# Moving the fourth product of a seven-product matrix unit to the unit's own end

## The chip, the cores and the metric

One NeuronCore of a Trainium2 chip runs the whole program. Its engines each run their own instructions in order and meet only at semaphores: TensorE (PE in the profile, with its weight loads as PEld), VectorE (DVE), ScalarE (ACT), GpSimd (POOL) and SyncE (SP), which issues the loads. The metric is the device time of one execution in microseconds.

## The reference, cut to what matters

Two layers, each a mixer (retention and stick-breaking attention) followed by an MLP; only the MLP is touched:

```python
for l in range(DEPTH):                                   # 2 layers, D_MODEL 1024, SEQ 512, D_FF 4096
    x = x + gate1 * _mixer(h, ...)
    h2 = _modulate(_rmsnorm(x, norm_mlp_g[l]), shift2, scale2)
    u = jnp.square(jax.nn.relu(h2 @ w_up[l]))            # 512 x 1024 @ 1024 x 4096
    x = x + gate2 * (u @ w_down[l])                      # 512 x 4096 @ 4096 x 1024
```

Everything is float32.

## The kernel before, in words

Activations lie transposed: channels on partitions in eight tiles of 128, the 512 tokens along the free axis. A float32 operand is split into a high part (rounded) and a low part (the rest), and each product is three matmuls, hi·hi, hi·lo and lo·hi. ScalarE makes the high part of the weights (`w_hi`, `wx_hi`), GpSimd or VectorE subtracts to get the low part (`w_lo`, `wx_lo`).

The MLP runs in four quarters f = 0 to 3 of D_FF. A quarter has four up units (j = 0 to 3, 256 columns of `w_up` each) and four down units (j = 4 to 7). 11 of a layer's 32 units are **plain units**: in the usual one two `half_unit`s, each with eight tiles k of three 128x512 matmuls into one bank of `proj`. The other 21 are **seven-product units**: up units of f = 1 to 3, and down units 5, 6 and 7 of f = 0 to 2. They use a Strassen-Winograd scheme on 2x2 blocks: seven half-size products instead of eight. A product (`half_product`, line 1568) is twelve 128x256 matmuls. Products 1, 6, 7 and 4 accumulate one after the other in one PSUM bank, the chain bank `att[:, q % 2]` of unit q, and between them the chain's value is taken out:

- after 1, ScalarE copies it (line 1007, `first_copied`), and only then may product 6 be added;
- after 6, ScalarE copies it (line 1022, `sixth_copied`), and only then may product 7 be added;
- after 7, VectorE's `join_22` (line 2287) adds the copied fifth product to it into the bank's other half, and only then may product 4 be added.

Products 5 and 3 accumulate in a second bank (`FIFTH`; its value after 5 is copied in line 1011), product 2 goes to a third (`FIRST_TILE`), and `joined_11` and `joined_12` (lines 2346 and 2350) add the copies to them. Products 5, 6 and 3 take their weights from `wx`; 1, 2, 7 and 4 from `w`. The weight blocks that aren't plain columns are sums: VectorE makes them a unit ahead in `sum_weights_13` (line 2222, into the buffer `third`, for product 7; line 2223, in place, for product 5) and `sum_weights_24` (lines 2230 and 2233, for 6 and 3; its low part is `low_sums`, line 2239). ScalarE's `seven_split` and GpSimd's `seven_low` turn all this into high and low parts, step by step, for the next unit while the present one runs (ScalarE's calls of it are `ahead`).

PE's order in unit q is 1, 5, then product 4 **of the unit before**, then 6, 3, 2, 7. A unit's fourth product is thus made in the next unit; for up unit 3 it is put between tiles k = 1 and k = 2 of the plain down unit 4. Two products lie between any two steps of a chain.

After an up unit its two 128x512 tiles of u are finished on ScalarE and VectorE: relu of the first tile (line 1030, needs products 2 and 3 joined), its square (`square_first`, line 2275), copies (`high_u`, lines 976 and 977), the low part (`low_u`, line 2245); the second tile needs product 4 and goes through `relu_second` (line 983), `square_second` (line 2281), `high_u`, `low_u`. For f < 3 VectorE also makes sums of the tiles for the down units (`sum_tu`, line 2262). The plain down unit 4 reads these tiles in the order k = 0 to 7 and waits for each (`u_split`); k = 6 and 7 come from up unit 3. After a down unit the tiles are added to x (`add_tile`, line 2313).

SP loads 1 MB of weights for each unit, two buffers deep, when the low parts of the unit two before are made.

Of the kernel before, what the change touches and what calls it, by code (L numbers as in the profile page):

```python
# [13 lines left out]
KT = D // P  # L14
# [24 lines left out]
MLP = MIX + 4  # L39
# [101 lines left out]
def hybrid_trunk(nc, x, c, norm_mix_g, w_in, w_ret_out, w_sb_out, w_mix_out, norm_mlp_g,  # L141
# [7 lines left out]
    with ctx:  # L149
# [327 lines left out]
        def _(pool):  # L477
# [23 lines left out]
            def seven_low(layer, unit):  # L501

                s = unit % 2
                q = seven(layer, *divmod(unit - MLP, 8))
                second = raw_block(s)[:, A21, :, :]
                pool.wait_ge(seven_hi, 5 * q + 1)
                for k in range(0, KT, 2):
                    ins = pool.tensor_tensor(w_lo[:, 2 * s, k:k + 2, :], w_raw[:, s, k:k + 2, 0:P],  # L508
                                             w_hi[:, 2 * s, k:k + 2, :], ALU.subtract)
                ins.then_inc(seven_lo, 1)  # L510
                pool.wait_ge(seven_hi, 5 * q + 2)
                for i in range(0, PAIRS, 2):
                    ins = pool.tensor_tensor(w_lo[:, 2 * s + 1, 2 * i:2 * i + 4:2, :], third[:, i:i + 2, :],  # L513
                                             w_hi[:, 2 * s + 1, 2 * i:2 * i + 4:2, :], ALU.subtract)
                ins.then_inc(seven_lo, 1)
                pool.wait_ge(seven_hi, 5 * q + 3)
                for i in range(0, PAIRS, 2):
                    ins = pool.tensor_tensor(wx_lo[:, 0, i:i + 2, :], second[:, i:i + 2, :],
                                             wx_hi[:, 0, i:i + 2, :], ALU.subtract)
                ins.then_inc(seven_lo, 1)  # L520
                pool.wait_ge(seven_hi, 5 * q + 4)
                pool.wait_ge(sums_made, 4 * q + 4)
                for k in range(1, KT, 4):
                    ins = pool.tensor_tensor(w_lo[:, 2 * s + 1, k:k + 3:2, :], w_raw[:, s, k:k + 3:2, P:2 * P],
                                             w_hi[:, 2 * s + 1, k:k + 3:2, :], ALU.subtract)
                ins.then_inc(lo_ready, 4)
# [18 lines left out]
        def _(act):  # L545
# [51 lines left out]
            def seven_split(layer, f, j, which):  # L597

                s, slot = j % 2, 2 * (j % 2)
                q = seven(layer, f, j)  # L600
                if which == 0:
                    act.wait_ge(raw_in[s], 16 * (layer * LAYER_PAIRS + 4 * f + (MLP + j) // 2 + 1))
                    ins = act.activation(w_hi[:, slot, :, :], w_raw[:, s, :, 0:P], ACT.Copy)  # L603
                elif which == 1:
                    act.wait_ge(sums_made, 4 * q + 1)
                    ins = act.activation(w_hi[:, slot + 1, 0:KT:2, :], third, ACT.Copy)  # L606
                elif which == 2:
                    act.wait_ge(sums_made, 4 * q + 2)
                    ins = act.activation(wx_hi[:, 0, :, :], raw_block(s)[:, A21, :, :], ACT.Copy)
                elif which == 3:  # L610
                    act.wait_ge(sums_made, 4 * q + 4)
                    ins = act.activation(wx_hi[:, 1:3, :, :], sums_24(j), ACT.Copy)
                else:
                    ins = act.activation(w_hi[:, slot + 1, 1:KT:2, :], w_raw[:, s, 1:KT:2, P:2 * P], ACT.Copy)
                ins.then_inc(seven_hi, 1)
# [134 lines left out]
            for layer in range(DEPTH):  # L750
# [234 lines left out]
                def seven_unit(pair, f, j):  # L985
# [11 lines left out]
                    if after_seven:  # L997
                        act.wait_ge(made[7], q)
                    else:
                        products(pair, MLP + DOWN, 1)  # L1000
                    ahead(0)
                    if after_up:
                        high_u(f, 2 * j - 2)
                    act.wait_ge(made[1], q + 1)
                    if q > 0:
                        act.wait_ge(joined_11, q)
                    act.activation(relu_t[:, 0, 0:HALF], chain_bank(q), ACT.Copy).then_inc(first_copied, 1)
                    act.wait_ge(made[5], q + 1)
                    if q > 0:
                        act.wait_ge(joined_22, q)  # L1010
                    act.activation(fifth, FIFTH, ACT.Copy).then_inc(fifth_copied, 1)
                    ahead(1)
                    ahead(2)
                    if after_up:
                        relu_second(q - 1)
                    elif after_seven:
                        act.wait_ge(made[4], q)
                    ahead(4)
# [3 lines left out]
                    act.activation(relu_t[:, 0, HALF:SEQ], chain_bank(q), ACT.Copy).then_inc(sixth_copied, 1)  # L1022
                    if after_up:
                        high_u(f, 2 * j - 1)
# [30 lines left out]
                def down(pair, f):  # L1055

                    q = seven(layer, f, DOWN + 1)
                    if f > 0:
                        high_u(f, KT - 2)
                        act.wait_ge(made[7], q)  # L1060
                        seven_split(layer, f, DOWN + 1, 0)
# [15 lines left out]
                def last_down(pair, f):  # L1077
                    q = seven(layer, f, DOWN - 1)
                    high_u(f, KT - 2)
                    act.wait_ge(made[7], q + 1)  # L1080
                    split_weights(pair, MLP + DOWN + 1, 0)
# [31 lines left out]
        def _(pe):  # L1113
# [301 lines left out]
            for layer in range(DEPTH):  # L1415
# [189 lines left out]

                def fourth(pair, f, j):

                    q, s = seven(layer, f, j), j % 2
                    wait_t(f, j, T4)
                    pe.wait_ge(lo_ready, 8 * pair + 4 * (MLP + j) + 4 + LO_CREDIT)  # L1610
                    pe.wait_ge(joined_22, q + 1)
                    half_product(4, wide, in_slot(2 * s + 1, 1), t_block(j < DOWN, T4), chain_bank(q), False, True)

                def seven_unit(pair, f, j):
# [15 lines left out]
                    wait_t(f, j, T1)  # L1630
                    pe.wait_ge(seven_lo, 3 * q + 3)
                    if q > 0:
                        pe.wait_ge(joined_12, q)
                    half_product(5, wx, in_extra(0), t_block(up, T1), FIFTH, True, False)
                    if j == 0:
                        fourth(pair - 4, f - 1, DOWN + 3)
                    elif j != DOWN + 1:
                        fourth(pair, f, j - 1)
                    wait_t(f, j, T2)
# [3 lines left out]
                    pe.wait_ge(fifth_copied, q + 1)  # L1643
                    half_product(3, wx, in_extra(2), block_of(up, 1, 1), FIFTH, False, True)
                    if j == 0:
                        tile_read(f - 1, DOWN + 3, 0)
# [4 lines left out]
                    half_product(2, wide, in_slot(2 * s, 1), block_of(up, 1, 0), FIRST_TILE[:, 0:HALF], True, True)  # L1651
                    wait_t(f, j, T3)
                    pe.wait_ge(sixth_copied, q + 1)
                    half_product(7, wide, in_slot(2 * s + 1, 0), t_block(up, T3), chain_bank(q), False, False)

                def quarter(pair, f):
# [7 lines left out]
                    for m in range(4 if f < QUARTERS - 1 else 2 if layer < DEPTH - 1 else 3):  # L1664
# [3 lines left out]
                        for half in range(2):  # L1668
                            begins = m == half == 0
                            half_unit(pair, MLP + DOWN + m, half, y_hi, y_lo,  # L1670
                                      (lambda k: pe.wait_ge(u_split, KT * (4 * layer + f) + k + 1)) if begins else None,
                                      (lambda: fourth(pair, f, DOWN - 1)) if begins and f > 0 else None, 2)

# [23 lines left out]
        def _(dve):  # L1697
# [281 lines left out]
            for layer in range(DEPTH):  # L1979
# [236 lines left out]
                def sum_weights_13(f, j):  # L2216
# [3 lines left out]
                    if q > 0:  # L2220
                        dve.wait_ge(seven_lo, 3 * q - 1)
                    dve.tensor_tensor(third, block[:, A11, :, :], block[:, A21, :, :], ALU.subtract).then_inc(sums_made, 1)
# [93 lines left out]
                def seven_unit(f, j):  # L2316
# [8 lines left out]
                    elif after_down:  # L2325
                        add_tile(*before, 0)
                    if j != DOWN + 1:
                        join_22(q - 1)
                    if before_seven:
                        sum_weights_13(nf, nj)  # L2330
                        sum_weights_24(nf, nj)
                    if after_up:
                        first_of_u(*before)
                        square_second(*before)
                        second_of_u(*before)
                    elif after_down:
                        add_tile(*before, 1)
                    if j == DOWN + 1:
                        low_tu(f, T4)
                    if f == 0 and j >= DOWN + 2:  # L2340
                        low_t(j - DOWN - 1)
# [37 lines left out]
                def down(pair, f):  # L2379
                    if f > 0:  # L2380
                        square_first(f, 3)
                        join_22(seven(layer, f, 3))
                        sum_weights_13(f, DOWN + 1)
# [14 lines left out]
                def last_down(pair, f):  # L2398
                    square_first(f, 3)
                    join_22(seven(layer, f, 3))  # L2400
                    first_of_u(f, 3)
# [60 lines left out]
```

## Time and profile before

| | us |
|---|---|
| median of 3 runs | 2267.39 |
| the profiled execution, its time | 2267.97 |
| its span, first to last instruction | 2266.1 |
| PE busy in the span | 2243.7 |
| DVE / ACT / POOL busy | 1421.7 / 1065.8 / 1294.5 |
| granted TensorE clock, mean | 0.999 |

The profiled execution took 1.9 us more than its span, and 0.6 us more than the median. A busy PE means only that matmuls lie in it: matmuls overlap, and the ends shown are modelled, so how dense they are is read from their starts. The six stretches of seven-product units lie at 864 to 1099 us (layer 0) and 1976 to 2210 us (layer 1), each with a plain unit behind it.

### The profile page before, as it was taken

What the parts mean: (1) busy time and instruction counts of PE and PEld (TensorE: products, weight loads), DVE (VectorE), ACT (ScalarE), POOL (GpSimd) and SP (SyncE); (2) the same over time, 40 slices, a digit from 0 to 9 for tenths busy, and PEclk for the clock granted to TensorE, in tenths of its full rate; (3) what the DMA queues carried; (4) which work ended last, traced back from release to release, by engine and by line L of the source; (5) the groups of instructions that cost most, each with busy time, mean ns of one, the idle gap of its engine ahead of it and who ended that gap; (6) DMA issues with size and microseconds to landing.
All of it is one profiled execution on the core that took longest, in us unless ns stands there. A gap on an engine that the chain in (4) does not pass through costs nothing.

```text
span 2266.1 us, 32935 instructions
## 1 busy us (share of the span) xinstructions
PE 2243.7 (99%) x13072; PEld 1940.6 (86%) x13072; DVE 1421.7 (63%) x1967; ACT 1065.8 (47%) x1463; POOL 1294.5 (57%) x1574
## 2 busy tenths in 40 slices
PE   7999999999999999999999999999999999999999
PEld 5888888888888889999988888888888789899998
DVE  5776668546663369878576767441666524798873
ACT  4332233256676265655433323232666843655652
POOL 4554554544454568878655455454444444798783
PEclk9999999999999999999999999999999999999999
DMA  9444544322222322333334544222222222233232
GB/s 304 138 153 150 167 138 149 131 75 75 75 75 82 105 76 93 112 110 96 122 118 152 167 129 155 79 93 92 76 75 71 71 88 89 85 115 100 95 111 75
DMA packets 242106, 252.81 MB, mean 112 GB/s; under 512 B 3984, under 2 KB 237600, under 8 KB 241952
## 3 DMA queue, kind: packets, MB, share of 16 engines
q1 hardware_dynamic: 240272, 247.00, 33.4%
q10 hardware_dynamic: 1680, 3.70, 0.5%
q8 instruction: 104, 1.70, 0.3%
q14 instruction: 50, 0.41, 0.1%
HBM read 248.59 MB, written 2.10 MB: 111 GB/s over the span
## 4 chain that ended last, share of the span: by engine, by line
PE 94%; POOL 2%; DVE 2%; ACT 1%; DMA 1%; issue 1%; SPq 0%; DVEq 0%; ACTq 0%
PE proj L1245 45%; PE att L1568 17%; PE proj L1268 5%; PE proj L1302 4%; PE att L1285 4%; PE proj L1285 4%; PE att L1458 2%; PE att L1508 2%; PE att L1333 2%; PE proj L1333 2%; PE att L1518 1%; PE att L1496 1%; PE att L1440 1%; PE proj L1407 1%; PE att L1471 1%; POOL w_lo L508 1%
## 5 line engine op out<-in xcount | busy, mean ns | idle before, releaser
L539 POOL TENSOR_TENSOR w_lo<-w_raw,w_hi 128x256 fp32r<-128x256 f32 x1136 | 918.6, 842 | 857.0 <-ACT w_hi L585 718.9
L1245 PE MATMUL proj<-h_hi,w_hi 128*128 128x512 f32 x1024 | 405.5, 396 | 0.0
L1245 PE MATMUL proj<-h_hi,w_lo 128*128 128x512 f32 x1024 | 399.3, 390 | 0.0
L1245 PE MATMUL proj<-h_lo,w_hi 128*128 128x512 f32 x1024 | 398.8, 389 | 0.0
L585 ACT ACTIVATE w_hi<-w_raw 128x1024 fp32r<-128x1024 f32 (+1 forms) x264 | 266.0, 1016 | 229.0 <-PE proj L1245 103.8
L1245 PEld LDWEIGHTS proj<-h_hi,w_lo 128*128 128x128 f32 x1024 | 192.2, 188 | 41.0
L1245 PEld LDWEIGHTS proj<-h_hi,w_hi 128*128 128x128 f32 x1024 | 192.3, 188 | 40.3 <-issue 1.6
L1245 PEld LDWEIGHTS proj<-h_lo,w_hi 128*128 128x128 f32 x1024 | 192.6, 188 | 37.8
L508 POOL TENSOR_TENSOR w_lo<-w_raw,w_hi 128x256 fp32r<-128x256 f32 x168 | 164.4, 1009 | 72.4 <-ACT w_hi L603 72.4
L1245 PE MATMUL proj<-y_hi,w_hi 128*128 128x512 f32 x496 | 193.1, 389 | 0.0
L1245 PE MATMUL proj<-y_lo,w_hi 128*128 128x512 f32 x496 | 193.1, 389 | 0.0
L1245 PE MATMUL proj<-y_hi,w_lo 128*128 128x512 f32 x496 | 192.9, 389 | 0.0
L1739 DVE SCALAR_TENSOR_TENSOR slab<-slab,c_act 128x256 f32<-128x256 f32 x280 | 175.3, 626 | 9.9
L594 ACT ACTIVATE w_hi<-w_raw 128x512 fp32r<-128x512 f32 x64 | 37.0, 625 | 200.2 <-PE proj L1285 131.6
L1245 PEld LDWEIGHTS proj<-y_hi,w_lo 128*128 128x128 f32 x496 | 93.1, 188 | 19.3
L1245 PEld LDWEIGHTS proj<-y_hi,w_hi 128*128 128x128 f32 x496 | 93.1, 188 | 19.0
L1245 PEld LDWEIGHTS proj<-y_lo,w_hi 128*128 128x128 f32 x496 | 93.2, 188 | 19.0
L2103 DVE TENSOR_TENSOR_SCAN slab<-slab,work 128x1280 f32<-128x1280 f32 x32 | 91.4, 2857 | 1.1
L2101 DVE SCALAR_TENSOR_TENSOR work<-att,work 128x1280 f32<-128x1280 f32 x32 | 47.6, 1488 | 60.9 <-ACT work L866 60.9
L2111 DVE TENSOR_TENSOR work<-att,slab 128x1280 f32<-128x1280 f32 x32 | 47.7, 1492 | 51.4 <-PE att L1508 51.4
L829 ACT ACTIVATE work<-proj 128x512 f32<-128x512 f32 x32 | 19.1, 598 | 122.4 <-PE proj L1245 122.4
L513 POOL TENSOR_TENSOR w_lo<-decay_t,w_hi 128x256 fp32r<-128x256 f32 x84 | 72.9, 888 | 1.3 <-ACT w_hi L606 1.3
(376 smaller groups left out, 5944.9 us busy)
## 6 DMA issues: line engine op xcount, KB each, us to landing
w_raw<-in_w_in SPq DMA_DIRECT2D x88, 1024.0 KB, 5.1
slab<-in_w_ada SPq DMA_DIRECT2D x42, 1024.0 KB, 6.3
w_raw<-in_w_up SPq DMA_DIRECT2D x32, 1024.0 KB, 5.4
w_raw<-in_w_down SPq DMA_DIRECT2D x32, 1024.0 KB, 5.1
w_raw<-in_w_ret_out SPq DMA_DIRECT2D x16, 1024.0 KB, 5.2
w_raw<-in_w_sb_out SPq DMA_DIRECT2D x8, 1024.0 KB, 5.0
w_raw<-in_w_mix_out SPq DMA_DIRECT2D x8, 1024.0 KB, 5.1
ya<-in_x SPq DMA_DIRECT2D x1, 2048.0 KB, 7.9
```

The source lines that it names most:

```text
L508: ins = pool.tensor_tensor(w_lo[:, 2 * s, k:k + 2, :], w_raw[:, s, k:k + 2, 0:P], w_hi[:, 2 * s, k:k + 2, :], ALU.subtract)
L513: ins = pool.tensor_tensor(w_lo[:, 2 * s + 1, 2 * i:2 * i + 4:2, :], third[:, i:i + 2, :], w_hi[:, 2 * s + 1, 2 * i:2 * i + 4:2, :], ALU.s ...
L539: ins = pool.tensor_tensor(w_lo[:, slot, k:k + 2, :], w_raw[:, s, k:k + 2, P * j:P * (j + 1)], w_hi[:, slot, k:k + 2, :], ALU.subtract)
L585: ins = act.activation(w_hi[:, 2 * s + j, ks, :], w_raw[:, s, ks, P * j:P * (j + 1)], ACT.Copy)
L1245: last = pe.matmul(proj[:, j, :], w[:, slot, k, :], a[:, k, :], start=k == 0 and n == 0, stop=k == KT - 1 and n == 2)
L1268: last = pe.matmul(first_bank if j == 0 and first_bank is not None else proj[:, j, :], w[:, slot, k, :], a[:, k, :], start=k == 0 and n == ...
L1285: last = pe.matmul(v_of(t).rearrange("p (a n) -> p a n", a=4), a[:, k, t * P:(t + 1) * P], w[:, :, k, :], start=k == 0 and n == 0, stop=k ...
L1302: last = pe.matmul(proj[:, t // 2, UNIT * (t % 2):UNIT * (t % 2 + 1)].rearrange("p (a n) -> p a n", a=2), a[:, k, t * P:(t + 1) * P], w[:, ...
L1333: last = pe.matmul(dst, w[:, slot, k, :], a[:, k, HALVES[t]], start=k == 0 and i == 0, stop=k == KT - 1 and i == 2)
L1568: last = pe.matmul(bank, w[b][at(i)], rows[a](i), start=begins and i == j == 0, stop=ends and i == PAIRS - 1 and j == 2, skip_group_check= ...
L1739: ins = dve.scalar_tensor_tensor(acc, raw[:, k, :], c_act[:, k:k + 1], acc, ALU.mult, ALU.add)
L2103: own.link(dve.tensor_tensor_scan(logits[:, a, ::-1], carry_t[:, ::-1], terms[:, a, ::-1], 0.0, ALU.mult, ALU.add))
```

## The change

Product 4 is made in its own unit, at its end, and PE's order becomes 1, 5, 6, 3, 7, 2, 4: one product stands between the steps of the chain where there were two. Nothing is added to or taken from the computation; all orders and waits follow the new place:

- VectorE: `join_22` of unit q moves from the start of the next unit's work into unit q's own, ahead of `second_of_u` (low part and sums of the second tile of the unit before). `sum_weights_24` moves behind `square_second`. The subtraction into `third` waits for all of GpSimd's three steps on that unit and not for two.
- ScalarE: in an up unit the copy of product 1 goes ahead of `high_u` of the first tile; the splits `ahead(1)`, `ahead(2)` and `ahead(4)` go behind the copy of product 6. The first split of the next weights waits for product 2, not 7.
- ScalarE and GpSimd: the block for product 5 (s1) is split before the block for product 7 (s3, `third`), so product 5 waits for two of GpSimd's steps and product 7 for the third.

```diff
 # PE, seven_unit
-                    pe.wait_ge(seven_lo, 3 * q + 3)
+                    pe.wait_ge(seven_lo, 3 * q + 2)
                     half_product(5, wx, in_extra(0), t_block(up, T1), FIFTH, True, False)
-                    if j == 0:
-                        fourth(pair - 4, f - 1, DOWN + 3)
-                    elif j != DOWN + 1:
-                        fourth(pair, f, j - 1)
...
                     half_product(3, wx, in_extra(2), block_of(up, 1, 1), FIFTH, False, True)
+                    pe.wait_ge(sixth_copied, q + 1)
+                    pe.wait_ge(seven_lo, 3 * q + 3)
+                    half_product(7, wide, in_slot(2 * s + 1, 0), t_block(up, T3), chain_bank(q), False, False)
...
                     half_product(2, wide, in_slot(2 * s, 1), block_of(up, 1, 0), FIRST_TILE[:, 0:HALF], True, True)
-                    half_product(7, ...)
+                    pe.wait_ge(lo_ready, 8 * pair + 4 * (MLP + j) + 4 + LO_CREDIT)
+                    pe.wait_ge(joined_22, q + 1)
+                    half_product(4, wide, in_slot(2 * s + 1, 1), t_block(up, T4), chain_bank(q), False, True)
 # ACT, seven_unit
                     ahead(0)
-                    if after_up:
-                        high_u(f, 2 * j - 2)
                     act.wait_ge(made[1], q + 1)
+                    if after_up:
+                        act.wait_ge(u_ready, KT * (4 * layer + f) + 2 * j - 1)
                     act.activation(relu_t[:, 0, 0:HALF], chain_bank(q), ACT.Copy).then_inc(first_copied, 1)
+                    if after_up:
+                        high_u(f, 2 * j - 2)
...
-                    ahead(1)
-                    ahead(2)
                     if after_up:
                         relu_second(q - 1)
                     act.wait_ge(made[6], q + 1)
                     act.activation(relu_t[:, 0, HALF:SEQ], chain_bank(q), ACT.Copy).then_inc(sixth_copied, 1)
+                    ahead(1)
+                    ahead(2)
+                    ahead(4)
 # DVE, seven_unit and sum_weights_13
-                        dve.wait_ge(seven_lo, 3 * q - 1)
+                        dve.wait_ge(seven_lo, 3 * q)
...
-                    if j != DOWN + 1:
-                        join_22(q - 1)
                     if before_seven:
                         sum_weights_13(nf, nj)
-                        sum_weights_24(nf, nj)
                     if after_up:
                         first_of_u(*before)
                         square_second(*before)
-                        second_of_u(*before)
+                    if before_seven:
+                        sum_weights_24(nf, nj)
+                    join_22(q)
+                    if after_up:
+                        second_of_u(*before)
```

## Rows read from the trace of the kernel before

**Rows 1.** The page: busy time of each engine, its share of the span, instructions.
```profile
PE 2243.7 (99%) x13072; PEld 1940.6 (86%) x13072; DVE 1421.7 (63%) x1967; ACT 1065.8 (47%) x1463; POOL 1294.5 (57%) x1574
```

**Rows 2.** Timeline of PE: start, duration, instruction, idle time before it and releaser.
```profile
865.64 0.28 PE L1568 MATMUL att<-y_hi,w_lo 128*128 128x256 f32 x1
866.20 0.36 PE L1568 MATMUL att<-h_hi,wx_hi 128*128 128x256 f32 x1 [0.28 <-POOL wx_lo L518]
...
904.79 0.28 PE L1568 MATMUL att<-h_hi,w_hi 128*128 128x256 f32 x1
...
936.22 0.39 PE L1245 MATMUL proj<-y_hi,w_lo 128*128 128x512 f32 x1
936.50 0.35 PE L1568 MATMUL att<-t_hi,w_hi 128*128 128x256 f32 x1
```

**Rows 3.** Windows, line 1568 alone: stretch, its length, busy PE (matmuls), PEld, clock, DMA.
```profile
864.33:935.06 70.73, 69.84 (x576) 69.24 (x575) 1.00 0.33 105
947.55:1016.95 69.40, 69.33 (x576) 69.11 (x575) 1.00 0.33 107
...
sum 418.65, PE 416.85 PEld 414.93; mean PE 69.48 PEld 69.15
```

**Rows 4.** PE's waits: engine, line, releaser, us in total, times, longest.
```profile
PE att L1568 <- POOL wx_lo L518: 1.0, 3, 0.4
```

**Rows 5.** Timeline of ACT from up unit 3 of f = 1 into plain unit 4.
```profile
934.70 0.60 ACT L1030 ACTIVATE work<-att 128x512 f32<-128x512 f32 x1 [2.88 <-DVE att L2350]
936.06 0.39 ACT L976 ACTIVATE work<-att 128x256 f32<-128x256 f32 x1 [0.76 <-DVE att L2275]
936.34 0.59 ACT L977 ACTIVATE y_hi<-att 128x512 fp32r<-128x512 f32 x1
936.82 1.06 ACT L603 ACTIVATE w_hi<-w_raw 128x1024 fp32r<-128x1024 f32 x1
938.21 0.60 ACT L983 ACTIVATE work<-att 128x512 f32<-128x512 f32 x1 [0.33 <-PE att L1568]
939.57 0.60 ACT L977 ACTIVATE y_hi<-att 128x512 fp32r<-128x512 f32 x1 [0.76 <-DVE att L2281]
```

**Rows 6.** Timeline of DVE over the same stretch.
```profile
931.85 0.69 DVE L2245 TENSOR_TENSOR y_lo<-att,y_hi 128x512 fp32r<-128x512 f32 x1 [1.02 <-ACT y_hi L977]
...
933.82 0.43 DVE L2346 TENSOR_TENSOR att<-work,att 128x256 f32<-128x256 f32 x1 [0.29 <-PE att L1568]
934.16 0.42 DVE L2350 TENSOR_TENSOR att<-work,att 128x256 f32<-128x256 f32 x1
935.33 0.70 DVE L2275 TENSOR_TENSOR att<-work,att 128x512 f32<-128x512 f32 x1 [0.74 <-ACT work L1030]
935.93 0.42 DVE L2287 TENSOR_TENSOR att<-ada_rows,att 128x256 f32<-128x256 f32 x1
...
938.84 0.70 DVE L2281 TENSOR_TENSOR att<-work,att 128x512 f32<-128x512 f32 x1 [0.36 <-ACT work L983]
940.20 0.69 DVE L2245 TENSOR_TENSOR y_lo<-att,y_hi 128x512 fp32r<-128x512 f32 x1 [0.67 <-ACT y_hi L977]
```

**Rows 7.** Timeline of PE in plain unit 4: tile 2 starts, tile 7 starts.
```profile
938.01 0.40 PE L1245 MATMUL proj<-y_hi,w_hi 128*128 128x512 f32 x1
...
941.43 0.39 PE L1245 MATMUL proj<-y_hi,w_hi 128*128 128x512 f32 x1
```

**Rows 8.** Timeline of DVE in up unit j = 1 of f = 1, layer 0.
```profile
905.36 0.69 DVE L2275 TENSOR_TENSOR att<-work,att 128x512 f32<-128x512 f32 x1
...
911.29 0.69 DVE L2281 TENSOR_TENSOR att<-work,att 128x512 f32<-128x512 f32 x1
912.65 0.69 DVE L2245 TENSOR_TENSOR y_lo<-att,y_hi 128x512 fp32r<-128x512 f32 x1 [0.66 <-ACT y_hi L977]
...
916.04 0.69 DVE L2275 TENSOR_TENSOR att<-work,att 128x512 f32<-128x512 f32 x1
```

**Rows 9.** Line 2222 alone: shortest, median and longest of 42, in ns.
```profile
L2222 DVE TENSOR_TENSOR decay_t<-w_raw x42: 682/1077/3778, 852.4 to 2191.2; 128x512 f32<-128x512 f32 x42
```

More of the change, by code:

```diff
@@ L512, in seven_low @@
                 for i in range(0, PAIRS, 2):
-                    ins = pool.tensor_tensor(w_lo[:, 2 * s + 1, 2 * i:2 * i + 4:2, :], third[:, i:i + 2, :],
-                                             w_hi[:, 2 * s + 1, 2 * i:2 * i + 4:2, :], ALU.subtract)
+                    ins = pool.tensor_tensor(wx_lo[:, 0, i:i + 2, :], second[:, i:i + 2, :],
+                                             wx_hi[:, 0, i:i + 2, :], ALU.subtract)
                 ins.then_inc(seven_lo, 1)
@@ L517, in seven_low @@
                 for i in range(0, PAIRS, 2):
-                    ins = pool.tensor_tensor(wx_lo[:, 0, i:i + 2, :], second[:, i:i + 2, :],
-                                             wx_hi[:, 0, i:i + 2, :], ALU.subtract)
+                    ins = pool.tensor_tensor(w_lo[:, 2 * s + 1, 2 * i:2 * i + 4:2, :], third[:, i:i + 2, :],
+                                             w_hi[:, 2 * s + 1, 2 * i:2 * i + 4:2, :], ALU.subtract)
                 ins.then_inc(seven_lo, 1)
@@ L604, in seven_split @@
                 elif which == 1:
-                    act.wait_ge(sums_made, 4 * q + 1)
-                    ins = act.activation(w_hi[:, slot + 1, 0:KT:2, :], third, ACT.Copy)
-                elif which == 2:
                     act.wait_ge(sums_made, 4 * q + 2)
                     ins = act.activation(wx_hi[:, 0, :, :], raw_block(s)[:, A21, :, :], ACT.Copy)
+                elif which == 2:
+                    ins = act.activation(w_hi[:, slot + 1, 0:KT:2, :], third, ACT.Copy)
                 elif which == 3:
@@ L997, in seven_unit @@
                     if after_seven:
-                        act.wait_ge(made[7], q)
+                        act.wait_ge(made[2], q)
                     else:
@@ L1011, in seven_unit @@
                     act.activation(fifth, FIFTH, ACT.Copy).then_inc(fifth_copied, 1)
-                    ahead(1)
-                    ahead(2)
                     if after_up:
                         relu_second(q - 1)
-                    elif after_seven:
-                        act.wait_ge(made[4], q)
-                    ahead(4)
                     act.wait_ge(made[6], q + 1)
@@ L1022, in seven_unit @@
                     act.activation(relu_t[:, 0, HALF:SEQ], chain_bank(q), ACT.Copy).then_inc(sixth_copied, 1)
+                    ahead(1)
+                    ahead(2)
+                    if after_seven:
+                        act.wait_ge(made[4], q)
+                    ahead(4)
                     if after_up:
@@ L1059, in down @@
                         high_u(f, KT - 2)
-                        act.wait_ge(made[7], q)
+                        act.wait_ge(made[2], q)
                         seven_split(layer, f, DOWN + 1, 0)
@@ L1079, in last_down @@
                     high_u(f, KT - 2)
-                    act.wait_ge(made[7], q + 1)
+                    act.wait_ge(made[2], q + 1)
                     split_weights(pair, MLP + DOWN + 1, 0)
@@ L1604, in wait_t @@
                         pe.wait_ge(t_ready, 4 * layer + which + 1)
[L1606 to L1612, printed above, removed]
                 def seven_unit(pair, f, j):
@@ L1644, in seven_unit @@
                     half_product(3, wx, in_extra(2), block_of(up, 1, 1), FIFTH, False, True)
+                    wait_t(f, j, T3)
+                    pe.wait_ge(sixth_copied, q + 1)
+                    pe.wait_ge(seven_lo, 3 * q + 3)
+                    half_product(7, wide, in_slot(2 * s + 1, 0), t_block(up, T3), chain_bank(q), False, False)
                     if j == 0:
@@ L1651, in seven_unit @@
                     half_product(2, wide, in_slot(2 * s, 1), block_of(up, 1, 0), FIRST_TILE[:, 0:HALF], True, True)
-                    wait_t(f, j, T3)
-                    pe.wait_ge(sixth_copied, q + 1)
-                    half_product(7, wide, in_slot(2 * s + 1, 0), t_block(up, T3), chain_bank(q), False, False)
+                    wait_t(f, j, T4)
+                    pe.wait_ge(lo_ready, 8 * pair + 4 * (MLP + j) + 4 + LO_CREDIT)
+                    pe.wait_ge(joined_22, q + 1)
+                    half_product(4, wide, in_slot(2 * s + 1, 1), t_block(up, T4), chain_bank(q), False, True)
                 def quarter(pair, f):
@@ L1670, in quarter @@
                             half_unit(pair, MLP + DOWN + m, half, y_hi, y_lo,
-                                      (lambda k: pe.wait_ge(u_split, KT * (4 * layer + f) + k + 1)) if begins else None,
-                                      (lambda: fourth(pair, f, DOWN - 1)) if begins and f > 0 else None, 2)
+                                      (lambda k: pe.wait_ge(u_split, KT * (4 * layer + f) + k + 1)) if begins else None)
                 for f in range(QUARTERS - 1):
@@ L2381, in down @@
                         square_first(f, 3)
-                        join_22(seven(layer, f, 3))
                         sum_weights_13(f, DOWN + 1)
@@ L2399, in last_down @@
                     square_first(f, 3)
-                    join_22(seven(layer, f, 3))
                     first_of_u(f, 3)
```

## The prediction

> **What bounds the kernel now.** First the page: PE is busy 99% of the span [rows 1], so time is won or lost only where PE's matmuls stand further apart than they must. A busy share can't show that, so I read their starts. In the seven-product stretches the matmuls of 128x256 start 0.12 us apart: the last of a product 1 starts at 865.64 us, and the next would follow at 865.76; it starts at 866.20, because product 5 waited for GpSimd [rows 2]. (The waits view counts three such waits and 1.0 us for them [rows 4]; it measures from the modelled ends of matmuls, so starts tell more.) A product of twelve is 1.44 us, a unit of seven 10.08 us. Then the windows view over the six stretches: each holds 576 matmuls, which at 0.12 us are 69.12 us; the six last 418.65 us together instead of 414.72 [rows 3]. So **3.93 us** is all that waiting costs there, 1.61 us of it in the first stretch (70.73 us) and 0.28 us in the second (69.40 us). Whatever the change does to waits, it can't give back much more than this.
>
> Next the timelines of DVE and ACT, to see how late each step may be before PE feels it. Two delays are wanted: a product of twelve is reported done 1.64 us after its first matmul starts (the inserted product 4 starts at 936.50 [rows 2], its reader on ACT at 938.21 [rows 5]: 1.71 us, of which 0.07 is explained below), and PE starts 0.15 us after the operation that it waited for ends (line 2287 ends at 936.35 [rows 6], PE at 936.50).
>
> **What the change removes.** The number of matmuls stays the same.
>
> - Waits inside the stretches. Product 5 of the first two seven-product units in f = 0 waits for `wx_lo`, the last but one of GpSimd's steps; with s1 ahead of s3 that step comes one earlier, and two instructions on GpSimd are more than the wait of 0.44 us. The remaining waits are those of the deferred product 4 for `join_22`, which stood on DVE behind the work of the following unit; it now comes 1.6 us after product 7 and has product 2 to hide under. I take all 3.93 us as removed.
> - The six insertions of product 4 into a plain unit (f = 1 to 3, two layers). It starts 0.28 us after the matmul before it [rows 2], where the fifteen matmuls of tiles 2 to 6 take 3.42 us or 0.23 each [rows 7]; and it lasts from 936.50 to 938.01 us [rows 2, 7], 1.51 instead of 1.44 us. That is 0.12 us each, **0.7 us** for six.
>
> Sum: 4.6 us back.
>
> **What it adds, in the steady units.** I lay out the new order from the start of a unit's product 1: 5 at 1.44, 6 at 2.88, 3 at 4.32, 7 at 5.76, 2 at 7.20, 4 at 8.64 us. Each copy has one product to hide under. Product 1 is done at 1.64, a copy of 128x256 takes 0.39 (line 976, of that size [rows 5]), PE may start 0.15 later, at 2.18; product 6 is due at 2.88. The other two steps are alike (the join takes 0.42 [rows 6]). Cover 0.7 us, cost nothing, as long as ACT and DVE are there in time.
>
> ACT comes to the first copy only after `square_first` of the unit before has read the buffer. With 0.69 for that square [rows 8], 0.05 to pass on, 0.39 for the copy and 0.15, the square must start by 1.60 us into the unit. Before, it started at 905.36 in a unit begun at 904.79, so at 0.57, and a unit later (10.08 us on) at 1.17 [rows 2, 8]. After: DVE needs, from that square to the end of `square_second` at 911.98, 6.62 us with a `join_22` in it that takes 0.33 of its time (as one join follows another by 0.34 [rows 6]), so 6.29; then, from the low part at 912.65 to the next unit's square at 916.04, 3.39 [rows 8]. The new join can't start before product 7 is done, at 5.76 + 1.64 = 7.40; the next square then starts 0.33 + 3.39 later, at 11.12, which is **1.04 us** into the next unit. From there the 6.29 end at 7.33, before 7.40: it repeats. So the square stays 0.56 us inside its limit, and product 4 finds its join at 7.40 + 0.42 + 0.15 = 7.97, due 8.64. Cost nothing; but DVE's work, 6.29 + 0.33 + 3.39 = 10.01 us, fills a unit of 10.08, so this cover is thin and it is my slower rival. In down units DVE has no tile of u to finish, and more room. ACT's splits come later in a unit and GpSimd's steps with them, but product 1 of the next unit needs only the first split, which isn't delayed. SP's loads hang on the end of GpSimd's steps and move by under 1 us against a unit of 10 us. The longer wait for `third` puts DVE back by under 1 us at the first seven-product unit of f = 0, where product 4 still has about 0.5 us over by this arithmetic. None of these can gain, as PE didn't wait for them; I take 0 and put 0 to 1 us for the two layers into the range.
>
> **What it adds, at the end of an up quarter.** Here cover is lost. Before, product 4 of up unit 3 ran after tiles 0 and 1 of the plain unit, so the tiles of u had 1.44 us more. Now the plain unit starts at 10.08 after product 1 of unit 3, and its tile 7 is due after seven tiles of three matmuls at 0.228 (3.42 us for five tiles [rows 7]): 4.79 us, at **14.87**. Who makes it? The chain goes through ACT and DVE, each step from its row:
>
> - `join_22` on DVE at 7.40 (+0.33); then `second_of_u`, which before lay well ahead: low part and three sums, from 931.85 until the last ends at 933.53 (0.29 idle before the join at 933.82); DVE's next starts some 0.1 before such an end (935.93 against 936.03), so 1.60 us [rows 6]. So `joined_11` starts at 9.33 and not at 8.84 when product 2 is done.
> - `joined_12` 0.34 later (9.67), relu of the first tile 0.54 after that (934.16 to 934.70): 10.21. Square +0.63 (935.33): 10.84. Copy for the sums +0.73 (936.06): 11.57; high part +0.28: 11.85; split of the next weights +0.48 (936.82): 12.33 [rows 5, 6].
> - The split takes 1.06, and ACT's next starts 0.11 before its end, as the split itself did after the high part: relu of the second tile at 13.28. Before, this relu waited 0.33 us for PE's product 4, after the split [rows 5]; now product 4 is done at 10.28, and the split alone stands in front.
> - Square +0.63 (938.84): 13.91; high part +0.73 (939.57): 14.64; low part +0.63 (940.20): 15.27, its end 0.69 later, PE 0.15 later: 16.11 [rows 5, 6].
>
> So tile 7 waits 16.11 - 14.87 = **1.24 us** in f = 1 and 2, four times. In f = 3 there are no sums (the joins start at 8.84, 0.49 earlier) and no copy for them (0.28 earlier): 0.47 us, twice. Sum 4 x 1.24 + 2 x 0.47 = **5.9 us**. Tile 6 has its low part by 13.4 and is due at 14.19: no wait. Nothing downstream wins it back, as PE is dense there.
>
> **The sum.** -4.6 + 5.9 = +1.3 us on the profiled execution's 2267.97: 2269.3. That execution is 0.6 us above the median, so for the median I say **2268.6 us**. A measurement tells some 2% here (45 us) from no change; this is far inside.
>
> **The rivals.**
>
> 1. *The waits go, and none comes* (chance 0.17): tile 7 is in time, because the steps overlap more than their rows apart suggest. It would take 1.2 us off a chain of ten steps. 2267.4 - 4.6 = 2262.8 us. For it: before, the low part ended at 940.89 and tile 7 started at 941.43, without a wait [rows 6, 7]. Against: the chain can't start before product 2 is done, and the insertion gave it 1.44 us.
> 2. *DVE falls behind in the up units* (chance 0.14), the slower side. Place: product 6 of the up units 1 to 3, 18 of them. It decides when the square starts later than 1.60 us into a unit. One mechanism can do that: the subtraction into `third`, of two operands in SBUF, meets GpSimd's subtractions. It takes 0.68 us at best, 1.08 in the middle and 3.78 at worst [rows 9]. A worst one makes DVE 2.7 us late, 2.1 of it beyond the cover of 0.56. If that came in every third of the 18 units: 6 x 2.1 = 13 us, 2281 us; in all of them 38 us, 2306 us. Against: only one of 42 took as long.
>    The Trainium skill (SBUF — State Buffer, "SBUF: two separate sides") says that a VectorE instruction with two SBUF inputs and a GpSimd instruction that reads SBUF lock the shared port for the whole instruction, and that the later one blocks fully. The median row agrees with one such block, the longest is more than one; by that rule the move of these instructions against each other is a risk in itself, and the time would be this rival's.
> 3. *The new place changes nothing that counts* (chance 0.07): the old waits turn up at product 4 in its own unit, since `join_22` stays behind DVE's other work (the sums ahead of it), and tile 7 is in time. 2267.4 us.
>
> Forecast 0.62: between 2267 and 2272 us by the ends of its own terms (removed 4 to 4.6; tile 7 waits 0.9 to 1.5 us in f = 1 and 2, 0.3 to 0.8 in f = 3; others 0 to 1).
>
> **Range and chances.** To leave out no more than 2 in 10 it takes in rivals 1 and 3 and the low part of 2: **2262.5 to 2275 us**. Faster by over 2% can't come from 4.6 us: 0.01. Slower by over 2% would take 45 us, more than rival 2's last figure: 0.02. Within 2%: 0.97.
>
> **What would show it.** In the trace after: the six stretches hold 588 matmuls each (49 products, the fourth being inside) and last about 70.56 us (588 x 0.12) to within 0.3 us; the three waits for `wx_lo` are gone; line 2287 starts 7.4 us into each unit; the wait at line 1245 for `y_lo` appears six times with about 1.2 or 0.5 us. Wrong would be: a stretch longer than 71 us (rival 2), or no wait for `y_lo` (rival 1).

## The result, and the profile after

The changed kernel takes 2271.01 us in the median of 20 runs against 2267.06 us before: a ratio of 1.0018, 95% interval 1.0011 to 1.0024. The ratio leaves out one run of each kernel that lay far above the others (9389.69 and 3725.52 us). That is a loss of 4.0 us where 1.3 were forecast, both far inside 2%. The profiled execution took 2270.82 us (before 2267.97), with a span of 2269.1 us (before 2266.1); the two spans are 3.0 us apart, and the account below is made against these.

Lines after the change: `half_product` is line 1569, the plain unit's matmuls 1246, `join_22` 2280, the joins of product 2 and 3 2340 and 2344, `square_first` 2268, `square_second` 2274, `low_u` 2238, `low_t` 2206, the sum into `third` 2215, relu of the first and second tile 1031 and 982, the first split of weights still 603.

First the windows view over the six stretches of the changed kernel (line 1569 alone; columns as in [rows 3]):

```profile
864.07:935.55 71.48, 70.81 (x588) 70.56 (x587) 1.00 0.34 105
947.75:1018.30 70.55, 70.55 (x588) 70.50 (x587) 1.00 0.34 106
...
1976.90:2048.38 71.48, 70.81 (x588) 70.56 (x587) 1.00 0.33 104
...
sum 425.18, PE 423.83 PEld 423.13; mean PE 70.64 PEld 70.52
```

Each stretch now holds 588 matmuls, 70.56 us at 0.12 us each. Four of the six are dense to within 0.01 us; the first of each layer lasts 0.92 us too long. So the 3.93 us of [rows 3] are gone, and 1.8 us that were not forecast have come. (71.48 us is above the 71 us that the prediction gave as the sign of its slower rival; what made it so is shown below.) PE's waits in the changed kernel name what is left; of the rows, these two are new, and the one of [rows 4] is no longer there:

```profile
PE proj L1246 <- DVE y_lo L2238: 4.4, 6, 1.0
...
PE att L1569 <- DVE t_lo L2206: 1.3, 2, 0.7
```

Six waits at the plain unit, for the low part of a tile of u: the forecast loss. Two in the long stretches, for `t_lo`: the one it missed. The timeline of PE at the first of the six:

```profile
940.11 0.39 PE L1246 MATMUL proj<-y_hi,w_lo 128*128 128x512 f32 x1
941.48 0.50 PE L1246 MATMUL proj<-y_hi,w_hi 128*128 128x512 f32 x1 [0.98 <-DVE y_lo L2238]
941.81 0.40 PE L1246 MATMUL proj<-y_lo,w_hi 128*128 128x512 f32 x1
```

Tile 7 starts 1.37 us after the last matmul of tile 6 and the matmul after it another 0.34 later, where 0.23 each is the pace of [rows 7]: 1.14 and 0.11, together 1.25 us lost, forecast 1.24. The three others in f = 1 and 2 cost the same to 0.01 us, the two of f = 3 0.49 us each (forecast 0.47). The chain that it waits for, on DVE and then on ACT, from up unit 3 (begun at 925.47):

```profile
932.87 0.43 DVE L2280 TENSOR_TENSOR att<-ada_rows,att 128x256 f32<-128x256 f32 x1 [2.72 <-PE att L1569]
...
934.80 0.42 DVE L2340 TENSOR_TENSOR att<-work,att 128x256 f32<-128x256 f32 x1
935.13 0.42 DVE L2344 TENSOR_TENSOR att<-work,att 128x256 f32<-128x256 f32 x1
936.30 0.69 DVE L2268 TENSOR_TENSOR att<-work,att 128x512 f32<-128x512 f32 x1 [0.75 <-ACT work L1031]
...
939.37 0.70 DVE L2274 TENSOR_TENSOR att<-work,att 128x512 f32<-128x512 f32 x1 [0.25 <-ACT work L982]
940.73 0.69 DVE L2238 TENSOR_TENSOR y_lo<-att,y_hi 128x512 fp32r<-128x512 f32 x1 [0.66 <-ACT y_hi L976]
```

```profile
937.79 1.06 ACT L603 ACTIVATE w_hi<-w_raw 128x1024 fp32r<-128x1024 f32 x1
938.74 0.60 ACT L982 ACTIVATE work<-att 128x512 f32<-128x512 f32 x1
```

Measured from 925.47, with the forecast in brackets: join 7.40 (7.40), product 2's join 9.33 (9.33), square 10.83 (10.84), split 12.32 (12.33), second relu 13.27 (13.28), low part 15.26 (15.27). In [rows 5] the second relu showed 0.33 us of idle time before it, waiting for PE; here it has none: the split alone holds it.

And the wait that was missed, DVE and then PE in the first up unit of f = 1 (begun at 894.30):

```profile
901.70 0.43 DVE L2280 TENSOR_TENSOR att<-ada_rows,att 128x256 f32<-128x256 f32 x1 [1.52 <-PE att L1569]
902.04 1.68 DVE L2206 TENSOR_TENSOR t_lo<-work,t_hi 128x1024 fp32r<-128x1024 f32 x1
```

```profile
902.82 0.28 PE L1569 MATMUL att<-h_hi,w_lo 128*128 128x256 f32 x1
903.77 0.39 PE L1569 MATMUL att<-t_hi,w_hi 128*128 128x256 f32 x1 [0.67 <-DVE t_lo L2206]
```

Product 4 is due at 902.94. In this unit alone it also needs the low part of the token sum T4, which DVE makes behind `join_22`, from 902.04 to 903.72. DVE had been idle for 1.52 us just before, because `join_22` was waiting for product 7.

The account: 3.93 + 0.7 us are gone, 4 x 1.25 + 2 x 0.49 = 6.0 us come at tile 7, 2 x 0.93 = 1.9 us at T4: +3.2 us, with the spans 3.0 us apart.

### The profile page after: what moved, and what is told of

Read it like the earlier page. It is cut to its first block, busy times and chain, and to the rows that moved or that the text cites. A ratio compares the mean times of both kernels' runs of the same rounds, so it can differ in the third digit from the quotient of the medians.

```text
span 2269.1 us, 32969 instructions
## 1 busy us (share of the span) xinstructions
PE 2242.9 (99%) x13072; PEld 1940.3 (86%) x13072; DVE 1401.4 (62%) x1967; ACT 1058.9 (47%) x1463; POOL 1286.6 (57%) x1574
## 4 chain that ended last, share of the span: by engine, by line
PE 95%; DVE 2%; ACT 1%; issue 0%; DMA 0%; ACTq 0%; SPq 0%; DVEq 0%
PE proj L1246 45%; PE att L1569 18%; PE proj L1269 6%; PE proj L1303 4%; PE att L1286 4%; PE proj L1286 4%; PE att L1459 2%; PE att L1509 2%; PE att L1334 2%; PE proj L1334 2%; PE att L1519 1%; PE att L1497 1%; PE att L1441 1%; PE proj L1408 1%; PE att L1472 1%; PE proj L1174 1%
## 5 line engine op out<-in xcount | busy, mean ns | idle before, releaser
L513 POOL TENSOR_TENSOR wx_lo<-w_raw,wx_hi 128x256 fp32r<-128x256 f32 x84 | 73.7, 897 | 27.2 <-ACT wx_hi L606 27.1
```

## The experiments

Each time stands against the kernel before on the same chip: 2267.26 us for the first four, 2267.18 us for the others. The interval of a ratio is some 2 us either way, as wide as most of the differences between these runs; so a cause is read from each run's trace, and the median only has to fit it.

**e1: T4 ahead of the join.**

```diff
+                    if f == 1 and j == 0:
+                        low_t(T4)
                     join_22(q)
                     if after_up:
                         second_of_u(*before)
                     if f == 0 and j >= DOWN + 2:
                         low_t(j - DOWN - 1)
-                    elif f == 1 and j == 0:
-                        low_t(T4)
```

> The changed kernel with one line moved: in the first up unit of f = 1, VectorE makes the low part of the token sum T4 ahead of join_22 and not behind it. Theory (the extra loss over the forecast is product 4 waiting for this low part, 0.93 us in each layer): both waits at product 4 vanish, the two long stretches fall from 71.48 to 70.56 us, 1.9 us in all, so about 2269.1 us against 2271.0. Rival (VectorE is simply too late there, whatever comes first): join_22 is then late by 1.7 us, product 4 waits as long for it, and the time stays at 2271.

Measured: 2269.09 us, ratio 1.0008 (0.9999 to 1.0017). The long stretches in the windows view, and DVE's timeline in the same unit:

```profile
863.95:934.50 70.55, 70.55 (x588) 70.50 (x587) 1.00 0.33 106
1975.91:2046.46 70.55, 70.55 (x588) 70.50 (x587) 1.00 0.33 105
```

```profile
899.97 1.55 DVE L2206 TENSOR_TENSOR t_lo<-work,t_hi 128x1024 fp32r<-128x1024 f32 x1
901.59 0.43 DVE L2280 TENSOR_TENSOR att<-ada_rows,att 128x256 f32<-128x256 f32 x1
```

The low part now lies in DVE's idle time, and `join_22` starts when product 7 lets it, as before. The theory holds to 0.1 us: the extra loss was an order on DVE, not its load.

**e2: the second relu ahead of the split.**

```diff
-                        act.wait_ge(made[2], q)
-                        seven_split(layer, f, DOWN + 1, 0)
                         relu_second(q - 1)
+                        act.wait_ge(made[2], q)
+                        seven_split(layer, f, DOWN + 1, 0)
```

(and the same in `last_down`)

> The changed kernel with one thing turned round on ScalarE at the end of an up quarter: the relu of the second tile comes ahead of the first split of the next weights. Theory (tile 7 of the plain unit is late because its chain on ScalarE and VectorE is too long, and the split is one link of it): in f = 3 the relu goes 0.95 us earlier and the wait of 0.49 us vanishes; in f = 1 and 2 VectorE's own order (two weight sums, the low part of tile 6 and a token sum ahead of the second square) lets only about 0.3 us of it through, so the four waits fall from 1.25 to about 0.9 us. Sum 2.3 us back: 2268.7. Rival (the chain is bound by VectorE alone): nothing changes, 2271.

Measured: 2268.78 us, ratio 1.0005 (0.9996 to 1.0014). PE's waits, then ACT and DVE at the end of the quarter f = 1:

```profile
PE proj L1246 <- DVE y_lo L2238: 2.6, 4, 0.6
```

```profile
938.31 0.61 ACT L982 ACTIVATE work<-att 128x512 f32<-128x512 f32 x1
938.79 1.07 ACT L603 ACTIVATE w_hi<-w_raw 128x1024 fp32r<-128x1024 f32 x1
```

```profile
939.23 0.41 DVE L2255 TENSOR_TENSOR work<-work,att 128x256 f32<-128x256 f32 x1
939.56 0.69 DVE L2274 TENSOR_TENSOR att<-work,att 128x512 f32<-128x512 f32 x1
```

Six waits have become four: those of f = 3 are gone. In f = 1 and 2 the relu (line 982) ends at 938.92, but the square (line 2274) starts at 939.56, right behind the token sum (line 2255) that stands ahead of it on DVE. So tile 7 still loses 0.91 us there, where it lost 1.25: taking one link off a chain shows the next, 0.3 us behind.

**e3: s1 ahead of s3 alone, on the kernel before.** The orders of GpSimd and ACT and the counts of the diff (product 5 waits for `3 * q + 2`, product 7 for `3 * q + 3`, `third` for `3 * q`); product 4 stays where it was.

> The kernel before with one part of the change alone: s1 is split ahead of s3, so product 5 waits for two of GpSimd's steps and product 7 for the third; VectorE's sum into third waits for all three. Theory (the four waits of product 5 in f = 0 come from GpSimd's order): they vanish, 0.51 + 0.62 + 0.47 + 0.67 = 2.3 us, and nothing else moves: 2264.8 against 2267.1. Rival (the longer wait of the sum into third costs VectorE as much as product 5 wins): 2267.

Measured: 2265.81 us, ratio 0.9994 (0.9986 to 1.0003). The waits of product 5 are gone, but a new one stands behind in each layer. DVE and PE of this run (line 2313 is `add_tile`, line 2287 `join_22`, line 1567 `half_product`):

```profile
874.73 0.73 DVE L2313 SCALAR_TENSOR_TENSOR x_T<-att,mod,x_T 128x512 f32<-128x512 f32 x1
875.39 0.41 DVE L2287 TENSOR_TENSOR att<-ada_rows,att 128x256 f32<-128x256 f32 x1
```

```profile
875.42 0.28 PE L1567 MATMUL att<-h_hi,wx_lo 128*128 128x256 f32 x1
875.95 0.36 PE L1567 MATMUL att<-tu_hi,w_hi 128*128 128x256 f32 x1 [0.25 <-DVE att L2287]
```

The deferred product 4 waits 0.41 us (due at 875.54) for a `join_22` that DVE makes behind additions to x; before, product 4 came 0.6 us later itself, because product 5 had waited that long. By the starts of PE's matmuls such a wait, 0.48 us with the late matmul behind it, came in both layers, and one of 0.48 us that product 4 had in layer 0 before went: 1.8 of the 2.3 us remain. The medians lie 1.5 us apart, which the interval doesn't tell from nothing. Neither theory nor rival was quite right: the loss isn't where the rival had it (the sum into `third`), but a next wait.

**e4: product 4 of unit 3 back between the plain unit's tiles.**

```diff
+                    if j != DOWN - 1:
+                        fourth(pair, f, j)
...
                             half_unit(pair, MLP + DOWN + m, half, y_hi, y_lo,
                                       (lambda k: pe.wait_ge(u_split, KT * (4 * layer + f) + k + 1)) if begins else None,
+                                      (lambda: fourth(pair, f, DOWN - 1)) if begins and f > 0 else None, 2)
```

> The changed kernel with product 4 of up unit 3 alone put back between tiles 1 and 2 of the plain unit. By the words of the prediction (the insertion gave the tiles of u 1.44 us more) the six waits at tile 7 vanish and 6.0 us come back: 2265. By the order of the products (tile 7 is one product closer to product 2, because product 7 now comes before product 2; wherever product 4 stands behind product 2, tile 7 is due at the same time) the waits stay at 1.1 and 0.4 us, shorter only by the 0.12 us that the insertion itself costs: 2271.

Measured: 2270.86 us, ratio 1.0016 (1.0007 to 1.0025). PE's waits (line 2245 is `low_u` in this run's kernel), and PE's timeline around the insertion:

```profile
PE proj L1246 <- DVE y_lo L2245: 4.2, 6, 1.0
```

```profile
935.24 0.39 PE L1246 MATMUL proj<-y_hi,w_lo 128*128 128x512 f32 x1
935.47 0.28 PE L1569 MATMUL att<-t_hi,w_hi 128*128 128x256 f32 x1
...
936.90 0.40 PE L1246 MATMUL proj<-y_hi,w_hi 128*128 128x512 f32 x1
```

All six waits stay, 0.02 us shorter each. So the reason given in the prediction falls: it isn't the insertion that gave the tiles time. What counts is the number of products between product 2, which starts the chain, and tile 7: before it was 7, two tiles, 4 and five tiles; now it is 4 and seven tiles, one product less, wherever 4 stands. The rows show a second thing: the inserted product follows in 0.23 us and lasts 1.43 us, so an insertion costs nothing by itself, against the 0.12 us that the second expectation still allowed it. The 0.12 us that the prediction put down to it were a wait for `join_22`.

**e5: the sums ahead of the join in unit 3.**

```diff
+                    if after_up and not before_seven:
+                        second_of_u(*before)
                     join_22(q)
-                    if after_up:
+                    if after_up and before_seven:
                         second_of_u(*before)
```

> The changed kernel with one thing moved on VectorE, in up unit 3 alone: the low part and the sums of the tile before (second_of_u) come ahead of join_22 and not behind it. Theory (of the 1.24 us at tile 7, 0.49 us come from VectorE being busy with these sums when product 2 is done): joined_11 starts 0.49 us earlier in f = 1 and 2, the four waits fall from 1.25 to about 0.76 us, f = 3 stays as it is; 2.0 us back, 2269.0. join_22 itself ends just in time for product 4. Rival (join_22 now comes too late): product 4 of unit 3 waits by what is won, 2271.

Measured: 2269.06 us, ratio 1.0008 (0.9999 to 1.0017). DVE and PE (line 2342 is `joined_11` in this run's kernel):

```profile
933.36 0.42 DVE L2280 TENSOR_TENSOR att<-ada_rows,att 128x256 f32<-128x256 f32 x1
934.23 0.43 DVE L2342 TENSOR_TENSOR att<-work,att 128x256 f32<-128x256 f32 x1 [0.45 <-PE att L1569]
```

```profile
940.91 0.50 PE L1246 MATMUL proj<-y_hi,w_hi 128*128 128x512 f32 x1 [0.49 <-DVE y_lo L2238]
```

The join of product 2 now waits for PE and not for DVE, and the idle time at tile 7 falls from 0.98 to 0.49 us. So 0.49 of the 1.25 us were `second_of_u`'s new place, as the working had it.

**e6: all of these together**, and behind unit 3 the token sum of tile 6 behind the second square:

```diff
-                        first_of_u(f, 3)
+                        low_u(f, 6)
                         square_second(f, 3)
+                        first_sum(f, 3)
```

> The changed kernel with all that the waits point to: the low part of T4 ahead of join_22, the relu of the second tile ahead of the split, second_of_u ahead of join_22 in up unit 3, and behind unit 3 the token sum of tile 6 behind the square of the second tile. Theory (these waits are the whole loss, and their parts add up): 1.9 us for T4, 1.0 us for the two waits of f = 3, and 4 x 1.07 us for those of f = 1 and 2, which keep about 0.2 us each: 7.1 us back, 2263.9, so some 3.3 us below the kernel before. Rival (a next wait stands right behind, as after the split of s1 alone, where product 4 took over part of what product 5 gave back): 2266 or more.

Measured: 2263.40 us, ratio 0.9983 (0.9974 to 0.9991): 3.8 us below the kernel before, where the changed kernel was 4.0 above it. The six stretches together (windows view):

```profile
sum 423.30, PE 423.30 PEld 423.02; mean PE 70.55 PEld 70.50
```

3528 matmuls of 0.12 us are 423.36 us: no wait is left in them. The waits at tile 7 no longer appear among PE's waits either, but the starts still show a remainder, here in f = 1:

```profile
939.22 0.48 PE L1246 MATMUL proj<-y_hi,w_hi 128*128 128x512 f32 x1
939.54 0.40 PE L1246 MATMUL proj<-y_lo,w_hi 128*128 128x512 f32 x1
```

Tile 7 starts on time, and the matmul after it 0.32 us later where 0.23 is the pace: 0.1 us in each of the four, where 0.2 was expected.

**e7: more work on VectorE.**

```diff
+                    if m < DOWN - 1:
+                        dve.wait_ge(u_half, KT * (4 * layer + f) + 2 * m + 1)
+                        for _ in range(2):
+                            own.link(dve.tensor_tensor(y_lo[:, 2 * m, :], u_bank(2 * m), y_hi[:, 2 * m, :], ALU.subtract))
                     low_u(f, 2 * m)
```

> The changed kernel with work added on VectorE: in up units 1 to 3 of f = 1 to 3 the low part of the first tile is made three times (the same result, some 0.75 us each time more). It measures the cover of 0.56 us that the forecast gave VectorE. Theory (VectorE's 10.0 us fill a unit of 10.08): 1.5 us more can't be hidden in f = 1 and 2; product 4 and product 6 wait, 5 to 9 us in all, hardly anything in f = 3 where there are no sums: 2276 to 2280. Rival (VectorE has more room than that): below 2273.

Measured: 2271.95 us in a single run, without an interval. The theory's figure is missed, the rival's holds. DVE in up unit 2 of f = 2 (begun at 998.41; line 2287 is the added work), then PE at product 4 of this unit and at product 6 of the next:

```profile
999.49 0.69 DVE L2268 TENSOR_TENSOR att<-work,att 128x512 f32<-128x512 f32 x1
1000.08 0.68 DVE L2215 TENSOR_TENSOR decay_t<-w_raw 128x512 f32<-128x512 f32 x1
...
1001.83 1.41 DVE L2287 TENSOR_TENSOR y_lo<-att,y_hi 128x512 fp32r<-128x512 f32 x2
...
1006.54 0.42 DVE L2280 TENSOR_TENSOR att<-ada_rows,att 128x256 f32<-128x256 f32 x1
```

```profile
1006.93 0.28 PE L1569 MATMUL att<-h_hi,w_lo 128*128 128x256 f32 x1
1007.11 0.36 PE L1569 MATMUL att<-t_hi,w_hi 128*128 128x256 f32 x1
...
1011.38 0.28 PE L1569 MATMUL att<-t_hi,wx_lo 128*128 128x256 f32 x1
1011.59 0.36 PE L1569 MATMUL att<-t_hi,wx_hi 128*128 128x256 f32 x1
```

With 1.44 us more, the join comes at 8.13 and not at 7.40, and product 4 waits just 0.06 us (due at 1007.05), product 6 of unit 3 0.09. With the second matmul of each, 0.07 us late, that is 0.3 us in each of the four quarters with f = 1 or 2, and 1.2 us in all where 5 to 9 were expected. The places and the kind of the waits are right, but the way from the square to the join took 7.05 us and not 6.29 + 1.44 = 7.73, so the cover was 0.7 us larger than reckoned.

**e8: product 4 in its old place, s1 ahead of s3, and the join first on VectorE.** On e3:

```diff
+                    if j not in (DOWN + 1, DOWN + 2):
+                        join_22(q - 1)
                     if after_up:
                         square_first(*before)
                     elif after_down:
                         add_tile(*before, 0)
-                    if j != DOWN + 1:
-                        join_22(q - 1)
...
                     seven_unit(f, DOWN + 1)
+                    join_22(seven(layer, f, DOWN + 1))
                     for half in range(2):
                         add_to_x(pair, MLP + DOWN, half, half, gates + KT * GATE2)
```

(and `join_22` ahead of `square_first` in `down` and `last_down`)

> The kernel before, product 4 in its old place, with s1 split ahead of s3 and join_22 of the unit before put first on VectorE, ahead of the additions to x and of the first square. Theory (all that the changed kernel removed can be had without moving product 4, since the waits came from GpSimd's order and from what stood ahead of join_22): the waits that were left with s1 alone vanish too, 2.2 us in the stretches and 0.7 us at the six insertions: 2262.9. Rival (the first square, now behind the join, makes tile 7 late): 2264 or more.

Measured: 2262.97 us, ratio 0.9982 (0.9973 to 0.9991), as forecast to 0.1 us. The six stretches (windows view):

```profile
sum 414.66, PE 414.66 PEld 414.38; mean PE 69.11 PEld 69.06
```

Dense as well (3456 x 0.12 = 414.72). Both e6 and e8 beat the kernel before by 4 us and lie within each other's intervals. So the waits could be removed without moving product 4 at all.

## Why the prediction was right, and where it was not

- **That the change neither wins nor loses 2%**: right, and for the reason given; the starts of PE's matmuls bounded the gain at 4.6 us, and e8, which removes just these waits, gained 4.2 us.
- **What is removed**: right in the sum, shown by the windows after. Its cause was wrong for the insertions (e4).
- **Tile 7**: right in place, number and size (1.25 and 0.49 us measured for 1.24 and 0.47), and its links are shown by e2 and e5. That the sizes agree to 0.02 us is luck in part: the working let PE start 0.15 us after the low part ends, as behind a join; it starts 0.06 us after it (941.42 to 941.48), and the second matmul, which the working let follow at the usual pace, comes 0.11 us late. The two errors cancel. The reason for the 1.44 us was put wrongly: product 7 moved ahead of product 2, not product 4 out of the plain unit (e4).
- **The steady units**: right. In the changed kernel line 2280 starts 7.40 us into 36 of its 42 units and 7.43 to 7.59 in the other six, the first of each stretch, and the square stands at 1.05 us in units 2 and 3 of f = 1 and 2, for 1.04. The sign that the prediction gave for its slower rival, a stretch longer than 71 us, came twice all the same (71.48 us), but PE lost that time at product 4 of a single unit, to the step that failed (next point), and not to VectorE falling behind.
- **The step that failed** is the one that took 0 for everything besides the steady up units and the end of an up quarter ("I take 0 and put 0 to 1 us for the two layers into the range"). It looked for new waits only at copies, joins, splits, loads and the sum into `third`, and not at the operands that the moved product 4 itself reads. In its own unit product 4 of the first up unit of f = 1 starts 8.64 us after product 1 and not 12.96 (before, products 1 and 5 of the next unit stood ahead of it), and T4's low part stood on DVE behind the moved join. This cost 1.9 us, shown by e1, beyond the 1 us at which the prediction bounded this term. With it the forecast would have been a loss of 3.2 us. That the time still lies between 2267 and 2272 us is owed to the width left for tile 7.
- **Rivals 1 and 3** needed tile 7 in time, and it wasn't. **Rival 2** (VectorE late) did not come. e7 shows that even its cover was underrated. Most of that is the sum into `third`: 0.68 us in e7's unit, 1.14 in the unit of [rows 8] (first line). The row of the changed kernel (second line), against [rows 9], shows the same over all 42:

```profile
906.28 1.14 DVE L2222 TENSOR_TENSOR decay_t<-w_raw 128x512 f32<-128x512 f32 x1
L2215 DVE TENSOR_TENSOR decay_t<-w_raw x42: 676/683/1227, 852.2 to 2194.9; 128x512 f32<-128x512 f32 x42
```

  The sum into `third` fell from 1.08 to 0.68 us in the middle, and from 3.78 to 1.23 at worst, so the move against GpSimd's work was a gain and not the rival's risk. What goes with it is GpSimd. Before, 36 of the 42 sums started while a subtraction of GpSimd was running, and the 6 others took 0.68 to 0.69 us. After, the 16 sums that took more than 0.75 us all started in one that had 0.3 us or more to go; the other 26 found none, or one with 0.12 us left. In up unit 2 of f = 2 the sum starts 0.09 us ahead of GpSimd's first subtraction, and it is GpSimd's that is long, 1.20 us. In the kernel before four of them in a row took 2.84 us together, beside the sum of 3.78 us, which started at 876.33 (last line):

```profile
999.78 0.68 DVE L2215 TENSOR_TENSOR decay_t<-w_raw 128x512 f32<-128x512 f32 x1
999.87 1.20 POOL L508 TENSOR_TENSOR w_lo<-w_raw,w_hi 128x256 fp32r<-128x256 f32 x1 [2.06 <-ACT w_hi L603]
...
876.72 2.84 POOL L508 TENSOR_TENSOR w_lo<-w_raw,w_hi 128x256 fp32r<-128x256 f32 x4
```

  The Trainium skill (SBUF — State Buffer, "Who interferes with whom") says that issue order decides which of the two blocks; these rows agree. No run moved that start alone, so the cause is argued, not shown.
- What stays open: the medians lie 4.0 us apart and the spans of the two profiled executions 3.0. The profiled execution of before was 0.9 us above its median; where that 0.9 us lay is open.

## What to carry to other kernels

On an engine that is 99% busy, measure the pitch of its instructions (from one start to the next) and sum what exceeds it: that bounds any reordering before a line is changed. When a step moves earlier, list everything that it waits for, one-time operands of the first unit too, and not only the chain that the move is about. And look for what stands ahead of the late step on its own engine first: here putting one VectorE operation first in its queue and one split earlier won as much as the best form of the larger reordering.

## What the runs showed that was not expected

- A product of 128x256 matmuls put between 128x512 ones costs PE nothing: 0.23 us to its start and 1.43 us to its end (e4).
- After a wait the second matmul comes late too: 0.34 us after the first instead of 0.23 at tile 7, and 0.19 to 0.22 instead of 0.12 in a product. In e6 it did so where the first matmul was on time.
- PE started 0.05 to 0.06 us after the end of a low part that it had waited for (tile 7 and T4), and 0.15 us after the end of a `join_22` (kernel before, e3). Why they differ no run shows.
- VectorE's subtraction of two SBUF operands took 0.68 or about 1.1 us, depending on where it lay against GpSimd's, so moving an operation changed its length, and with it the load of the engine.
